# Strassen panels for six of the eight blocks of a convolution's in-projection

## The edit

Blocks 0 and 1 of the in-projection stay plain. The 18 panels of blocks 2 to 7 become nine pairs: c, x and b panels of two neighbouring blocks. Each pair is seven products of 4 slices by 3 matmuls. The seven left operands need sums of quarters of h (token halves by halves of the 1024 inputs); VectorE forms them from the high and low parts of h (nine operations of 128 x 2048, `conv_sum`) and splits five of them with ScalarE (`conv_part_high`, `conv_part_low`), between the convolution steps of blocks 0 and 1. Weight sums are formed and split as in the FFN. VectorE adds the products (`conv_add`, 8 a pair), does the convolution on the sets in SBUF, and the gates come with every third pair. The loops over blocks become straight code. The first FFN takes 8 adaLN groups (one in two pairs, where it was one in four), the convolution 4, one in two pairs. The out-projection's weight rows are loaded at other times and the first three split in other places; results of the convolution stay in eight buffers, and all first halves are split ahead of the second halves.

```diff
@@ -56,6 +57,12 @@
 FFN_PRODUCTS = PRODUCTS * PAIRS
 PAIR_LOADS = 16 * (PAIRS - 2) // 2
 PAIR_COPIES, PAIR_ADDS = 4, 8
+CONV_PAIRS = 3 * (KB - PLAIN_BLOCKS) // 2
+PAIRS_TO = 0, PAIRS + CONV_PAIRS
+CONV_SUMS, CONV_PARTS = 9, (M4, M3, M1, M7, M6)
+SUM_T21, SUM_T22, SUM_M7, SUM_T11, SUM_M4, SUM_M1, SUM_T12, SUM_M3, SUM_M6 = range(1, CONV_SUMS + 1)
+CONV_HIGH_ORDER = (M4, M1, M7, M3, M6)
+READY_AT = {M4: SUM_M4, M1: SUM_M1, M7: SUM_M4, M3: SUM_M3, M6: SUM_M6}
...
 UNIT_AT = {3: 0, 5: 2, 6: 4, 7: 6}
+def conv_panels(p):
+    blk, which = PLAIN_BLOCKS + p // 3 * 2, p % 3
+    return ((3 * blk, 3 * blk + 1), (3 * blk + 3, 3 * blk + 4), (3 * blk + 2, 3 * blk + 5))[which]
+def conv_done_after(p):
+    return 5 + 5 * PLAIN_BLOCKS + sum(2 if j % 3 == 2 else 4 for j in range(p + 1))
+def raws_loaded(f, slot):
+    return f * (PAIR_LOADS + 16 * len(range(slot // 2, CONV_PAIRS, 2)))
...
+                            for k in range(2):
+                                ada_halves(i * (2 * ADA_GROUP) + (ADA_GROUP * G_FFN + 2 * e + k))
                 pair_loads(PAIRS - 2, 0)
                 sp.wait_ge(S["x_ready"], x_part_after(f, *X_PARTS[f][-1]))
                 sp.wait_ge(S["x6_ready"], 4 * f + 4)
...
-                ada_panel(ADA_GROUP * G_CONV + a, a % 2, 1)
-            def conv_loads(blk, e):
-                for j in range(3):
-                    panel(blk * 3 + (N_CONV + j), (e + j) % 2, pick(w_conv_in, blk * 3 + j), 1)
-                    for a in CONV_ADA[j]:
-                        ada_panel(blk * ADA_GROUP + (ADA_GROUP * G_CONV + a), a % 2, 1)
...
+            for j in range(3, 3 * PLAIN_BLOCKS):
+                panel(N_CONV + j, j % 2, w_conv_in[j], 1)
+            def conv_pair_loads(p):
+                u = PAIRS + p
+                if p == 1:
+                    sp.wait_ge(S["panel_split"], N_CONV_OUT)
+                elif p > 1:
+                    sp.wait_ge(S["unit_summed"], len(SUMMED) * (u - 1))
+                    sp.wait_ge(S["unit_low"], 2 * (u - 1))
+                for t in range(2):
+                    slot = raw_slots(p)[t]
+                    sp.dma_start(conv_raws[slot][:, :], w_conv_in[conv_panels(p)[1 - t]]).then_inc(S[f"raw_loaded{slot}"], 16)
+            def conv_ada(p):
...
+                if p < 2 * CONV_GROUPS:
+                    conv_ada(p)
+            last_product(M2)
+            conv_row_load(2)
+            sp.wait_ge(S["conv_done"], conv_done_after(CONV_PAIRS - 2))
+            conv_row_load(6)
+            last_product(M5)
+            conv_row_load(3)
+            last_product(M1)
+            conv_row_load(4)
+            conv_row_load(5)
+            sp.wait_ge(S["conv_lo"], KB + 2)
+            conv_row_load(7)
+            sp.wait_ge(S["conv_lo"], 2 * KB)
...
+            def conv_pairs():
+                def ready(p):
+                    for slot in raw_slots(p):
+                        pool.wait_ge(S[f"raw_loaded{slot}"], conv_raw_after(p, slot))
+                def total(p, l):
+                    if p == 0 and l == M5:
+                        pool.wait_ge(S["conv_done"], 5 * PLAIN_BLOCKS + 1)
+                    pool.wait_ge(S["unit_started"], PRODUCTS * (PAIRS + p) + l - 2)
+                    one, other, op = conv_terms(p, l)
+                    pool.tensor_tensor(conv_unit(p, l)[2][:, :], one, other, op).then_inc(S["unit_summed"], 1)
+                def low(p, l):
+                    unit = conv_unit(p, l)
+                    pool.wait_ge(S["unit_hi"], PRODUCTS * (PAIRS + p) + l + 1)
+                    pool.tensor_tensor(unit[1][:, :], unit[2][:, :], unit[0][:, :], ALU.subtract).then_inc(S["unit_ready"], 1)
+                def row_low(r):
+                    hi, lo = conv_rows[r]
+                    pool.wait_ge(S["w_hi_done"], N_CONV_OUT + r + 1)
+                    pool.tensor_tensor(lo[:, :], conv_row_raws[r][:, :], hi[:, :], ALU.subtract).then_inc(S["panel_split"], 1)
+                pool.wait_ge(S["h_ready"], H0[2] + 16)
+                ready(0)
+                total(0, 0)
+                for p in range(CONV_PAIRS):
+                    for l in range(PRODUCTS):
+                        if l + 1 < PRODUCTS and l + 1 in SUMMED:
+                            total(p, l + 1)
+                        elif l + 1 == PRODUCTS and p + 1 < CONV_PAIRS:
+                            ready(p + 1)
+                            total(p + 1, 0)
+                        if l in SUMMED:
+                            low(p, l)
+                    if p in (2, 3):
+                        row_low(p - 2)
+                row_low(2)
+            conv_pairs()
             ffn_units(1)
...
-                    if f == 0:
-                        ada_sums(i + G_FFN)
+                        if f == 0 and e % 2 == 1:
+                            ada_sums(i * 2 + (G_FFN + e // 2))
                 pe.wait_ge(S["modulated"], modulated_after(block_turns(2 * f + 1, LAT - 1)[1]))
                 out_rows(sub)
                 pair(PAIRS - 2, 0)
@@ -2077,19 +2195,46 @@
                     for _ in gemm_blocks(blk * 3 + (N_CONV + j), blk * 6 + (O_CONV + 2 * j), conv_ring[(e + j) % 2],
                                          (e + j) % 2, conv_half):
                         pass
-                ada_sums(blk + G_CONV)
+            def conv_pair(p):
+                u = PAIRS + p
+                for l in range(PRODUCTS):
+                    if p == 0 and l < 4:
+                        pe.wait_ge(S["gemm_evac"], 4 + O_END - 3 + l)
+                    elif l < 4:
+                        pe.wait_ge(S["c_added"], added_after(0, u - 1, (4, 6, 7, 8)[l]))
+                    elif l == 4:
+                        pe.wait_ge(S["c_copied"], copied_after(0, u, M2, 1))
+                    else:
+                        pe.wait_ge(S["c_copied"], copied_after(0, u, (M4, M3)[l - 5], 0))
+                        pe.wait_ge(S["c_added"], added_after(0, u, l - 4))
+                    if p == 0 and l in CONV_PARTS:
+                        pe.wait_ge(S["x_ready"], len(X_PARTS[0]) + CONV_PARTS.index(l) + 1)
+                    if l in LOW_BY_VECTOR:
+                        pe.wait_ge(S["unit_low"], 2 * u + LOW_BY_VECTOR.index(l) + 1)
+                    else:
+                        pe.wait_ge(S["unit_ready"], len(SUMMED) * u + SUMMED.index(l) + 1)
+                    of_hi, of_lo = conv_operand(l)
+                    for kb in range(4):
+                        begin, mm = products(bank(conv_bank(p, l)), conv_unit(p, l)[:2], kb, of_hi[:, kb, :], of_lo[:, kb, :],
+                                             kb == 0, kb == 3)
+                        if kb == 0:
+                            begin.then_inc(S["unit_started"], 1)
+                    mm.then_inc(S["product_full"], 1)
             conv_first_panels()
-            ada_sums(G_CONV)
             conv_block(1, 1)
-            with pe.Fori(1, KB // 2) as i:
-                conv_block(i * 2, 0)
-                conv_block(i * 2 + 1, 1)
...
+            def conv_block_out(blk, j, half):
+                dst, need = ((conv_c, 1), (conv_x, 1), (conv_b, 5))[j]
+                act.wait_ge(S["conv_done"], blk * 5 + need)
+                act.wait_ge(S["gemm_full"], blk * 6 + (O_CONV + 2 * j + half + 1))
+                copy(dst[:, cols_of(half)], bank(2 * ((blk + j) % 2) + half), "gemm_evac")
...
+            def conv_copies(p, kind):
+                c = conv_sets[p % 2]
+                act.wait_ge(S["product_full"], product_at(0, PAIRS + p, kind) + 1)
+                src = bank(conv_bank(p, kind))
+                if kind == M2:
+                    if p >= 2:
+                        act.wait_ge(S["conv_done"], conv_done_after(p - 2))
+                    copy(c[:, 2, :], src, "c_copied")
+                    copy(c[:, 3, :], src, "c_copied", scale=-1.0)
+                else:
+                    copy(c[:, int(kind == M3), :], src, "c_copied")
+            def conv_row_high(r):
+                act.wait_ge(S[f"row_loaded{r}"], row_loads(r, 2))
+                copy(conv_rows[r][0][:, :], conv_row_raws[r][:, :], "w_hi_done")
+            def conv_high(blk, half):
+                if half == 1:
+                    act.wait_ge(S["product_full"], product_at(0, PAIRS + CONV_PAIRS - 1, M7) + 1)
+                copy(mix_halves[1][0][half][:, blk, :], conv_m[blk][:, cols_of(half)], "conv_hi")
+            def conv_pair(p):
+                last = p == CONV_PAIRS - 1
+                for l in range(PRODUCTS):
+                    if 1 <= l <= 3:
+                        conv_copies(p, (M2, M4, M3)[l - 1])
+                    if p == 0 and l == 0:
+                        continue
+                    if l + 2 < PRODUCTS:
+                        conv_unit_high(p, l + 2)
+                    elif not last:
+                        conv_unit_high(p + 1, l + 2 - PRODUCTS)
+                    if last and l == 4:
+                        act.wait_ge(S["conv_done"], conv_done_after(CONV_PAIRS - 4))
```

(219 more changed lines are left out.)

131 lines of the change are left out of this document (66 added, 65 removed).

## What the kernel has to compute

```python
for l in range(2):
    mod = silu(c) @ ada_w[l] + ada_b[l]              # 6 vectors of 1024
    sh1, sc1, g1, sh2, sc2, g2 = split(mod, 6)
    h = rmsnorm(x, norm_w[l, 0]) * (1 + sc1) + sh1
    if l == 0: y = hgrn2_mixer(h, ...)
    else:
        gate_b, gate_c, xin = split(h @ w_in, 3)     # w_in: 1024 x 3072, the in-projection
        u = gate_c * xin
        v = dwconv3(u.reshape(rows, 64, 1024))       # width 3, along each grid row of 64 tokens
        y = (gate_b * v) @ w_out                     # 1024 x 1024
    x = x + g1 * rmsnorm(y, norm_w[l, 1])
    hf = rmsnorm(x, norm_w[l, 2]) * (1 + sc2) + sh2
    x = x + g2 * rmsnorm(swiglu(hf, ...), norm_w[l, 3])
```

## Where the time went without the edit

| | |
|---|---|
| device time, median of 3 | 2596.21 us (2593.95 to 2596.23) |
| profiled execution: time, span | 2599.73 us, 2597.7 us |
| busy in the span: TensorE (PE), weight loads (PEld) | 2526.1 us (97%), 2115.8 us (81%) |
| busy in the span: VectorE (DVE) | 1745.5 us (67%) |
| busy in the span: ScalarE (ACT), GpSimd (POOL) | 1112.6 us (43%), 1242.3 us (48%) |
| mean granted TensorE clock | 0.991 of full speed |
| first FFN's in-projection | about 941 to 1413 us |
| convolution: in-projection | about 1578 to 1844 us |
| second FFN's start | about 1960 us |

### One profiled run, no edit

One profiled execution on the slowest core, in us unless ns is written; L12 is line 12 of the kernel. 1 busy time (PEld: TensorE's weight loads), 2 busy tenths in 40 slices (PEclk: granted clock), 3 DMA queues, 4 the chain that ended last, 5 costly groups with the idle time before them and its releaser, 6 DMA issues.

```text
span 2597.7 us, 35777 instructions
## 1 busy us (share of the span) xinstructions
PE 2526.1 (97%) x12452; PEld 2115.8 (81%) x12452; DVE 1745.5 (67%) x2334; ACT 1112.6 (43%) x2089; POOL 1242.3 (48%) x810
## 2 busy tenths in 40 slices
PE   7999999999999999999999999999999999999998
PEld 5888888888878778888888877888787888888886
DVE  5377777767865466667667986666436555566898
ACT  5334534443443553343445475111264433434444
POOL 3121321432230047776768961444304776766983
PEclk9999999999999999999999999999999999999999
DMA  6223432441361443343456332323514223345533
GB/s 261 72 72 126 179 134 70 154 146 60 119 257 67 138 142 130 122 145 129 166 204 237 98 110 100 123 103 111 219 49 154 106 92 106 118 167 213 194 99 114
DMA packets 119634, 351.04 MB, mean 135 GB/s; under 512 B 12241, under 2 KB 12241, under 8 KB 116433
## 3 DMA queue, kind: packets, MB, share of 16 engines
q1 hardware_dynamic: 119504, 349.33, 38.5%
HBM read 258.58 MB, written 90.70 MB: 134 GB/s over the span
## 4 chain that ended last, share of the span: by engine, by line
PE 84%; DVE 7%; POOL 2%; ACT 2%; issue 2%; DMA 2%; SPq 1%; DVEq 0%; ACTq 0%; POOLq 0%
PE psum L1420 19%; PE psum L1422 19%; PE psum L1421 19%; PE psum L2005 4%; PE psum L2007 4%; PE psum L2006 4%; PE psum L1680 2%; PE psum L1682 2%; PE psum L1681 2%; PE psum L1632 2%; POOL row_unit_sum L1377 1%; PE psum L1619 1%; PE psum L1646 1%; PE psum L1454 1%; PE psum L1602 1%
## 5 line engine op out<-in xcount | busy, mean ns | idle before, releaser
L1420 PE MATMUL psum<-x_hi,unit 128*128 128x512 f32 x1232 | 481.3, 391 | 6.7 <-DVE x_lo L2746 6.7
L1421 PE MATMUL psum<-x_lo,unit 128*128 128x512 f32 x1232 | 480.0, 390 | 0.0
L1422 PE MATMUL psum<-x_hi,unit 128*128 128x512 f32 x1232 | 479.8, 389 | 0.0
L2746 DVE TENSOR_TENSOR c_set<-c_set,psum 128x512 f32<-128x512 f32 x352 | 233.8, 685 | 275.4 <-ACT c_set L2102 178.7
L1328 POOL TENSOR_TENSOR unit<-unit_sum,unit 128x512 fp32r<-128x512 f32 x200 | 293.8, 1477 | 5.8 <-ACT unit L2102 4.8
L1420 PEld LDWEIGHTS psum<-x_hi,unit 128*128 128x128 f32 x1232 | 231.9, 188 | 55.9 <-issue 4.1
L1422 PEld LDWEIGHTS psum<-x_hi,unit 128*128 128x128 f32 x1232 | 231.7, 188 | 48.2
L1421 PEld LDWEIGHTS psum<-x_lo,unit 128*128 128x128 f32 x1232 | 231.8, 188 | 47.7
L1420 PE MATMUL psum<-h_hi,w_hi 128*128 128x512 f32 x624 | 262.6, 421 | 1.8 <-DVE h_lo L2746 1.8
L1422 PE MATMUL psum<-h_hi,w_lo 128*128 128x512 f32 x624 | 244.2, 391 | 0.0
L2005 PE MATMUL psum<-row_unit_hi,part_hi 128*128 128x512 f32 x616 | 241.2, 392 | 3.0 <-DVE part_lo L2746 1.8
(11 more groups left out here) (321 smaller groups left out, 5636.8 us busy)
## 6 DMA issues: line engine op xcount, KB each, us to landing
ffn_raw<-in_w_ffn_in SPq DMA_DIRECT2D x80, 512.0 KB, 5.2
part_raw<-parts_kept SPq DMA_DIRECT2D x154, 256.0 KB, 2.7
parts_kept<-part_sums SPq DMA_DIRECT2D x22, 1280.0 KB, 5.3
out_raw<-in_w_ffn_out SPq DMA_DIRECT2D x44, 512.0 KB, 7.7
w_raw<-in_w_hgrn_in SPq DMA_DIRECT2D x40, 512.0 KB, 3.6
ada_raw<-in_ada SPq DMA_DIRECT2D x32, 512.0 KB, 4.9
conv_ada_raw<-in_ada SPq DMA_DIRECT2D x32, 512.0 KB, 4.3
units_kept<-stage_unit SPq DMA_DIRECT2D x28, 512.0 KB, 2.9
```

Source lines behind the costliest of these rows:

```text
L1420: begin = pe.matmul(out_ap, hi[:, a:b], rhs_hi, start=first, stop=False)
L1421: pe.matmul(out_ap, hi[:, a:b], rhs_lo, start=False, stop=False)
L1422: return begin, pe.matmul(out_ap, lo[:, a:b], rhs_hi, start=False, stop=last)
L2746: V.tensor_tensor(dst, a, b, op).then_inc(S[sem], 1)
```

## Measured

Slower: a run takes 3.3% more time than it did.

The changed kernel takes 2681.32 us (median of 4, 2677.77 to 2684.81) against 2596.03 us for the kernel before: a ratio of 1.033, 95% interval 1.0312 to 1.0348. It is 85 us slower, where a gain of 14 us was forecast.

What follows compares the result with a forecast made beforehand. The prediction took TensorE to bound the kernel where the change acts. 23.5 us saved less about 9 us of stalls gave a gain near 14 us: 2582 us, between 2573 and 2594.

Steps and rivals of the forecast that it cites:

- TensorE saves 23 to 24 us from one matmul in eight: In-projection, six blocks: about 190 us of matmuls become seven eighths, saving 23 to 24 us, all on TensorE's path.
- In the first FFN the extra adaLN work fits into VectorE's idle 32%, so 0 to 2 us: First FFN: 2.3 us more VectorE work in a pair of 18 us fits its idle time; 0 to 2 us allowed.
- they only change their stage: TensorE's adaLN sums, some 2 us of a block's 34 us, move to other stages; no cost was counted.
- VectorE at near 20 us a pair, against TensorE's 18 to 19, with 2 to 4 us of stalls in all: Convolution pairs after the first: VectorE slightly slower, but every third pair has only two gates; 2 to 4 us of stalls.
- TensorE stands 5 to 8 us at the start of the pairs: Convolution, first pair: VectorE's sums and splits, over 30 us, deliver the low parts late; TensorE idles 5 to 8 us.
- The sum: Whole kernel: 23.5 us saved less about 9 us of waits, a gain near 14 us.
- three allowances: Stalls allowed: 5 to 8 us at the pairs' start, 2 to 4 us in later pairs, 0 to 2 us in FFN.
- The way to the other side: Convolution: VectorE, slowed by GpSimd, paces nine pairs at 3 us more each, plus 8 us start; 2608 us; slower 0.07.

## Afterwards

### Why the prediction was wrong

The main cause of the slowdown is the order of issue on the one DMA queue of SyncE. The change doubles the adaLN half rows (128 x 512) from two to four per pair in the first FFN, and brings four per pair into the convolution's pairs. A half row's issue waits for VectorE to use the one that its buffer held before, and the next pair's raw weight panels stand behind them in the queue. GpSimd's weight sums, and TensorE after them, then wait for panels whose buffers are free. The prediction had no term for this queue: it put its waits at nothing. With the panels alone issued one pair ahead and all else as changed, the kernel took 2597.12 us in place of 2681.32: all but about 1 us of the loss.

- **TensorE saves 23 to 24 us from one matmul in eight.** The matmuls did go (108 of them), and nothing was wrong with counting them. But the step that took this as a gain on the path, because TensorE is the limit, failed: that held only as long as its weights came in time. From the convolution's first gate to the end the changed kernel lost 42.9 us; with the panels ahead it gained 10.9 us (977.9 against 988.8).
- **In the first FFN the extra adaLN work fits into VectorE's idle 32%, so 0 to 2 us.** This step was wrong twice. The stage lost 40.4 us. It asked how much work VectorE had, and not what waits for that work to be done. With the panels ahead the loss is 10.1 us, and 5.5 us once seven of eight of VectorE's adaLN operations are cut as well; what is then left has the four groups' sums on TensorE in it. Those sums were treated as free because they only change their stage, which is right for the total and not for the stage.
- **VectorE at near 20 us a pair, against TensorE's 18 to 19, with 2 to 4 us of stalls in all.** The convolution's pairs took 27.1 us each, and not by VectorE's amount of work: it was busy 131 of 200 us there. With the order mended it was 20.8 us with VectorE busy 135 of 150 us, so the count of its work was nearly right, and its price too low: seven of eight of its adaLN operations alone cost 8.5 us over both stages.
- **TensorE stands 5 to 8 us at the start of the pairs.** In the kernel with the panels ahead, TensorE waits 2.5, 0.5 and 3.6 us there for the first low parts, and its clock over those 24 us is 0.87. The step held in its idle time and left out the clock.
- **The sum.** The middles of the three allowances (5 to 8, 2 to 4 and 0 to 2 us) add to 10.5 us, not 9, so the gain by the prediction's own terms is 13 us. That changes nothing in the outcome.
- **The way to the other side** was told as VectorE setting the pace of all nine pairs, to 2608 us. With seven of eight of its adaLN operations in these stages cut from 512 columns to 8 and the old order kept, the kernel still took 2654.47 us, so this was neither the mechanism nor the size. What VectorE does decide is when a half row's buffer comes free.

The mended order gives back the loss, and not the forecast gain: 2597.12 us is the time of the kernel before (2598.07 us on that chip). With the adaLN operations cut as well it is 2588.58 us, a gain of 9.5 us; what keeps the rest of the 14 us away was not separated.

The kernel before had the warning. In its first FFN the queue that loads the raw panels already loaded VectorE's half rows, two a pair, and their issues waited for VectorE for 132.7 us in all between 960 and 1400 us. SyncE's queue in the kernel before:

```profile
1188.58 2.19 SPq L1032 DMA_DIRECT2D ffn_raw<-in_w_ffn_in  x2
1195.78 2.03 SPq L843 DMA_DIRECT2D ada_half<-in_ada  x2
1202.49 0.85 SPq L1032 DMA_DIRECT2D ffn_raw<-in_w_ffn_in  x2
1214.82 2.03 SPq L843 DMA_DIRECT2D ada_half<-in_ada  x2
```

With one row a pair, its issue waits only for the row of an earlier pair. With two, the second waits for the first of the same pair. The prediction never looked at the waits of that queue, nor at the place in VectorE's order where the rows are used: ahead of the first and behind the sixth addition of a pair in the first FFN, behind the second and the sixth in the convolution.

The clock made the waits dearer. In the convolution TensorE waited 47 us in the changed kernel and 10 us with the panels ahead, a difference of 37 us, while the time from the first gate to the end differs by 53.8 us. The other 17 us go with a granted clock of 0.87 in place of 0.99; they are found by difference, and no run measures the clock's share alone. The Trainium skill's "TensorE: Matmul & The Clock Gate", in its section on what is actually happening, has the array at half clock unless it has been busy of late; the trace agrees, with matmuls of the convolution's pairs 0.23 us apart before a wait of 4.4 us and 0.43 us apart from the fifth one after it.

### What to carry to other kernels

When a change adds a load to a queue that other loads share, write out the queue's order and ask of each entry what its wait needs and what stands behind it. A load into a single buffer that waits for a late consumer belongs behind the loads that the next stage needs, not ahead of them. An engine's idle share says whether new work fits, and nothing of who waits for its end. Where the added waits are short and many, count the slower clock after each of them too.

### What the runs showed of the hardware

The granted clock fell with waits of a few microseconds that came once a pair: 0.87 over 200 us in which TensorE was busy for 161. The matmuls around one such wait in the changed kernel, in order of time:

```profile
1763.12 0.39 PE L1539 MATMUL psum<-conv_x_lo,conv_unit_hi 128*128 128x512 f32 x1
1763.34 0.39 PE L1540 MATMUL psum<-conv_x_hi,conv_unit_lo 128*128 128x512 f32 x1
1768.11 0.47 PE L1538 MATMUL psum<-conv_x_hi,conv_unit_hi 128*128 128x512 f32 x1 [4.38 <-POOL conv_unit_lo L1505]
1768.42 0.40 PE L1539 MATMUL psum<-conv_x_lo,conv_unit_hi 128*128 128x512 f32 x1
1768.65 0.40 PE L1540 MATMUL psum<-conv_x_hi,conv_unit_lo 128*128 128x512 f32 x1
1768.89 0.47 PE L1538 MATMUL psum<-conv_x_hi,conv_unit_hi 128*128 128x512 f32 x1
1769.16 0.63 PE L1539 MATMUL psum<-conv_x_lo,conv_unit_hi 128*128 128x512 f32 x1
1769.58 0.63 PE L1540 MATMUL psum<-conv_x_hi,conv_unit_lo 128*128 128x512 f32 x1
1770.01 0.63 PE L1538 MATMUL psum<-conv_x_hi,conv_unit_hi 128*128 128x512 f32 x1
```

The first five starts after the wait are 0.23 to 0.31 us apart, as before it or little more. From the fifth matmul on they are 0.42 to 0.43 us apart, nearly twice the 0.22 to 0.23 us before the wait: the lower level, 1.2 GHz.

VectorE's operations with two operands in SBUF took longer while GpSimd worked. In the changed kernel:

```profile
1637.52 2.29 DVE L2961 TENSOR_TENSOR conv_x_sum<-conv_t,conv_t 128x2048 f32<-128x2048 f32 x1
...
1659.58 8.29 DVE L2961 TENSOR_TENSOR conv_x_sum<-conv_t,conv_t 128x2048 f32<-128x2048 f32 x2
```

GpSimd beside the latter:

```profile
1658.51 2.79 POOL L1303 TENSOR_TENSOR conv_w_hi<-conv_w_raw,zero 128x1024 fp32r<-128x1024 f32 x1 [5.66 <-PE psum L1538]
1661.37 4.34 POOL L1306 TENSOR_TENSOR conv_w_lo<-conv_w_raw,conv_w_hi 128x1024 fp32r<-128x1024 f32 x1
1665.67 3.35 POOL L1499 TENSOR_TENSOR conv_unit_sum<-conv_raw 128x512 f32<-128x512 f32 x1
```

One sum while GpSimd had no instruction took 2.29 us, two of the same size beside these three 8.29 us, 3.7 us more than twice the one alone. The Trainium skill's "SBUF — State Buffer", in the section on SBUF's two separate sides, has a VectorE instruction with two inputs in SBUF and a GpSimd instruction that reads SBUF take a shared pair of ports for the whole instruction, the other then waiting; these rows agree with it.
